# Order of the second block's projection: decay, rate, gate and latent columns first, r, k and v last

## The edit

The pieces are numbered in the new order, and every engine follows it. ScalarE takes the squares and the root of the latent norm before it makes the copies of the first r piece's second half and what follows; VectorE rotates the key part and scales the latents before its loop over r, k, v. The low-rank products still wait for the last value of `raw_taken` (27), which VectorE's reduces of the last v chunk now give, and all sixteen sigmoids follow one another.

```diff
@@ order of the weight pieces
-        n_rkv = n_wo + 4 * PIECES
-        n_wag = n_rkv + 6 * PIECES
+        n_wag = n_wo + 4 * PIECES
         n_c = n_wag + PIECES
-        n_low = n_c + 3 * PIECES
+        n_rkv = n_c + 3 * PIECES
+        n_low = n_rkv + 6 * PIECES
...
@@ SyncE, loads
-            with sp.Fori(0, 6) as i:
-                chunk(n_rkv, w_in2, i * CH, CH, shift=i * PIECES)
-
             chunk(n_wag, w_in2, WAG_COL, 3 * P)
             for j in range(3):
                 chunk(n_c + PIECES * j, w_in2, CQ_COL + sum(C_WIDTH[:j]), C_WIDTH[j])
+            with sp.Fori(0, 6) as i:
+                chunk(n_rkv, w_in2, i * CH, CH, shift=i * PIECES)
...
@@ GpSimd, low parts
-            for n in range(n_wag, n_low):
+            for n in range(n_wag, n_rkv):
                 low(n)
+            lows(n_rkv, n_low)
...
@@ TensorE
-            def rkv_chunk(i, j, **kw):
+            wide_chunk(n_wag, 0, 3 * P, begin=taken(16, turn_x))
+            for j in range(3):
+                if j == 1:
+                    pe.wait_ge(xT_taken, 2 * 24)
+                elif j == 2:
+                    pe.wait_ge(act_took, ACT_RKV + 2)
+                tok_chunk(n_c + PIECES * j, 2 + (1 + j) % 2, C_WIDTH[j])
+
+            def rkv_chunk(i, j):
 
                 if not isinstance(i, int):
-                    pe.wait_ge(raw_taken, i * 8 + (4 * j - 4))
-                wide_chunk(n_rkv + PIECES * j, 4 * j, CH, more=i * (2 * PIECES), **kw)
-
-            rkv_chunk(0, 0, begin=taken(16, turn_x))
-            rkv_chunk(0, 1)
+                    pe.wait_ge(raw_taken, i * 8 + (4 * j - 1))
+                elif j == 0:
+                    pe.wait_ge(raw_taken, 3)
+                else:
+                    pe.wait_ge(act_took, ACT_RKV + 6)
+                wide_chunk(n_rkv + PIECES * j, 4 * j, CH, more=i * (2 * PIECES))
+
+            for j in range(2):
+                rkv_chunk(0, j)
             with pe.Fori(1, 3) as i:
                 for j in range(2):
                     rkv_chunk(i, j)
-            pe.wait_ge(raw_taken, 4 * 5)
-            wide_chunk(n_wag, 0, 3 * P)
-            for j in range(3):
-                if j < 2:
-                    pe.wait_ge(raw_taken, 4 * 6)
-                else:
-                    pe.wait_ge(act_took, ACT_RKV + 2)
-                tok_chunk(n_c + PIECES * j, 2 + (1 + j) % 2, C_WIDTH[j])
...
@@ ScalarE
-            take_split(hf2, 8, 16, 16, n_rkv, [col("attn_norm_g_2", k) for k in range(KT)])
+            take_split(hf2, 8, 16, 16, n_wag, [col("attn_norm_g_2", k) for k in range(KT)])
...
-            for c in range(6):
-                rest_then_next(n_rkv + PIECES * c, rest=c > 0)
-            rest_then_next(n_wag)
+            rest_then_next(n_wag, rest=False)
             for j in range(3):
-                rest_then_next(n_c + PIECES * j, following=j < 2)
+                rest_then_next(n_c + PIECES * j)
...
                                accum_out=cstat[:, j:j + 1]).then_inc(c_sq, 1)
+            act.wait_ge(c_var, 1)
+            sqrt_of(crstd, crstd).then_inc(c_rstd, 1)
+            for c in range(6):
+                rest_then_next(n_rkv + PIECES * c, following=c < 5)
...
-            for r in range(4):
-                low_rank_out(r)
-            act.wait_ge(c_var, 1)
-            sqrt_of(crstd, crstd).then_inc(c_rstd, 1)
-            for r in range(4, 8):
+            for r in range(8):
                 low_rank_out(r)
...
@@ VectorE: the loop over r, k, v moves behind the latent norm
-            with dve.Fori(0, 3) as i:
-                own.enter(i, 4)
...
             dve.wait_ge(piece_done, n_wag + PIECES)
             for f in range(3):
                 add_halves(RAW[:, f, 1:L + 1], f, raw_taken)
-            dve.wait_ge(raw_taken, RAW_C)
+            dve.wait_ge(raw_taken, 3)
...
                 dve.tensor_scalar(CQ[:, j, :], CQ[:, j, :], crstd[:, j:j + 1], None, ALU.mult).then_inc(c_normed, 1)
+
+            with dve.Fori(0, 3) as i:
+                own.enter(i, 4)
+                for j in range(2):
+                    dve.wait_ge(piece_done, i * (2 * PIECES) + (n_rkv + PIECES * (j + 1)))
+                    for f in range(4):
+                        add_halves(RAW[:, f, 1:L + 1], 4 * j + f, raw_taken)
+                    dve.wait_ge(raw_taken, i * 8 + (4 * (j + 1) + 3))
...
+                own.leave(3)
```

More of the change, by code:

```diff
@@ L505, in width_of @@
                 return P
-            if n_c <= n < n_low:
+            if n_c <= n < n_rkv:
                 return C_WIDTH[(n - n_c) // PIECES]
@@ L2001, in _ @@
                 dve.tensor_scalar(CQ[:, j, :], CQ[:, j, :], crstd[:, j:j + 1], None, ALU.mult).then_inc(c_normed, 1)
+            with dve.Fori(0, 3) as i:
[5 more added lines that the diff above has]
+                    dve.wait_ge(raw_taken, i * 8 + (4 * (j + 1) + 3))
+                    own.link(dve.tensor_tensor(SH, RAW[:, :, 0:L], RAW[:, :, 1:L + 1], ALU.subtract))
+                    for f in range(4):
+                        last = dve.scalar_tensor_tensor(out=RKV[:, ds(8 * i + (4 * j + f), 1), :].rearrange("p o n -> p (o n)"),
+                                                        in0=SH[:, f, :], scalar=cols[:, ds(8 * i + (mu0 + 4 * j + f), 1)],
+                                                        in1=RAW[:, f, 1:L + 1], op0=ALU.mult, op1=ALU.add)
+                    own.link(last)
+                own.leave(3)
             R_, K_, V_ = RKV[:, 0:8], RKV[:, 8:16], RKV[:, 16:24]
```

## What the kernel has to compute

```python
def second_block(x, ...):
    h = rms_norm(x, attn_norm_g[l])
    proj = h @ w_in[l]
    shifted = token_shift(proj[..., :RWKV_SHIFT_DIM], rwkv_mu[l])
    h_r, h_k, h_v, h_w, h_a, h_g = _split(shifted, IN_SPLITS[:6])     # 3 x 1024, 64, 64, 160 columns
    c_q, c_kv, k_pe = _split(proj[..., RWKV_SHIFT_DIM:], IN_SPLITS[6:])  # 512, 512, 64 columns
    y_rwkv = rwkv7_mixer(h_r, h_k, h_v, h_w, h_a, h_g, ...)
    y_mla = mla_mixer(c_q, c_kv, k_pe, positions, ...)
    ...

# rwkv7_mixer begins with
    w_log = -jax.nn.softplus(-(w0 + jnp.tanh(h_w) @ w2)) - 0.5      # decay
    a = jax.nn.sigmoid(a0 + h_a @ a2)                                # rate
    g = jax.nn.sigmoid(h_g) @ g2                                     # gate
    kk = (k * k_k).reshape(hd)
# mla_mixer begins with
    q = (rms_norm(c_q, q_norm_g) @ w_uq) ...
    q_pe = apply_rope(q[..., QK_NOPE:], positions)
    kv = (rms_norm(c_kv, kv_norm_g) @ w_ukv) ...
```

## The kernel as it stood

| what | before |
|---|---|
| median of three runs | 2032.02 us |
| the three runs | 2027.43, 2032.02, 2035.02 us |
| profiled execution, its own time | 2036.01 us |
| its span | 2034.3 us |
| mean granted TensorE clock | 0.97 |
| TensorE busy | 1913.7 us, 94% |
| GpSimd busy | 1325.4 us, 65% |
| ScalarE busy | 811.4 us, 40% |
| VectorE busy | 883.2 us, 43% |

### One profiled run, no edit

How to read it: one execution, slowest core, us unless ns; L and a number is a source line. 1 busy time by engine, 2 the same in 40 slices (tenths; PEclk the granted TensorE clock), 3 DMA queues, 4 the chain that set the end, 5 groups by cost and what they waited for, 6 DMA issues and landing times.

```text
span 2034.3 us, 32434 instructions
## 1 busy us (share of the span) xinstructions
PE 1913.7 (94%) x13007; PEld 1588.0 (78%) x13007; DVE 883.2 (43%) x1117; ACT 811.4 (40%) x1088; POOL 1325.4 (65%) x671
## 2 busy tenths in 40 slices
PE   5779999999989899997999999999999999999997
PEld 2177788788757788897779877888888888888886
DVE  0035750062162254533854350575544555832323
ACT  2044444444443443344422344344333333343333
POOL 0075888888517859894343378588888888844442
PEclk9689999999999999998999989999999999999999
DMA  8943555555684535563200135455555555555553
GB/s 340 410 143 125 167 186 192 185 187 188 214 318 145 186 124 186 166 178 120 68 23 4 40 130 191 148 186 185 187 185 185 186 183 186 186 200 187 191 201 124
DMA packets 161587, 352.64 MB, mean 173 GB/s; under 512 B 6175, under 2 KB 18861, under 8 KB 154829
## 3 DMA queue, kind: packets, MB, share of 16 engines
q1 hardware_dynamic: 160589, 346.94, 50.9%
q10 hardware_dynamic: 896, 4.20, 0.5%
HBM read 349.02 MB, written 2.10 MB: 173 GB/s over the span
## 4 chain that ended last, share of the span: by engine, by line
PE 56%; POOL 22%; issue 15%; DMA 4%; ACT 1%; DVE 1%; POOLq 0%; DVEq 0%; SPq 0%; ACTq 0%
POOL WL L541 22%; PE bank L884 20%; PE bank L886 10%; PE bank L1181 5%; PE bank L838 5%; PE bank L840 5%; PE bank L839 5%; DMA WR<-in_w_ada 3%; PE bank L1101 1%; PE bank L1111 1%; PE bank L895 1%; PE bank L1144 1%; DMA WR<-in_w_in 0%; PE bank L916 0%; PE bank L917 0%
## 5 line engine op out<-in xcount | busy, mean ns | idle before, releaser
L541 POOL TENSOR_TENSOR WL<-WR,WH 128x1024 fp32r<-128x1024 f32 (+2 forms) x510 | 1229.7, 2419 | 530.8 <-ACT WH L1396 529.2
L1396 ACT ACTIVATE WH<-WR 128x1024 fp32r<-128x1024 f32 (+2 forms) x554 | 577.4, 1047 | 836.1 <-PE bank L840 460.8
L884 PE MATMUL bank<-HX,WH 128*128 128x512 f32 x1840 | 651.5, 399 | 6.2 <-POOL WL L541 4.8
L886 PE MATMUL bank<-HX,WL 128*128 128x256 f32 x1840 | 516.6, 281 | 0.0
L884 PEld LDWEIGHTS bank<-HX,WH 128*128 128x128 f32 x1840 | 345.7, 188 | 92.9 <-issue 5.7
L886 PEld LDWEIGHTS bank<-HX,WL 128*128 128x128 f32 x1840 | 347.6, 189 | 0.0
L838 PE MATMUL bank<-WH,HX 128*128 128x512 f32 (+2 forms) x864 | 335.6, 388 | 12.1 <-POOL WL L541 6.3
L840 PE MATMUL bank<-WH,HX 128*128 128x512 f32 (+2 forms) x864 | 333.0, 385 | 0.0
L839 PE MATMUL bank<-WL,HX 128*128 128x512 f32 (+2 forms) x864 | 333.0, 385 | 0.0
L838 PEld LDWEIGHTS bank<-WH,HX 128*128 128x128 f32 x864 | 164.1, 190 | 45.5 <-issue 11.4
L840 PEld LDWEIGHTS bank<-WH,HX 128*128 128x128 f32 x864 | 163.9, 190 | 30.9
(11 more groups left out here) (288 smaller groups left out, 1948.6 us busy)
## 6 DMA issues: line engine op xcount, KB each, us to landing
WR<-in_w_in SPq DMA_DIRECT2D x97, 1024.0 KB, 4.9
WR<-in_w_ada SPq DMA_DIRECT2D x48, 1024.0 KB, 7.9
WR<-in_ffn_w_gate SPq DMA_DIRECT2D x44, 1024.0 KB, 5.2
WR<-in_ffn_w_up SPq DMA_DIRECT2D x44, 1024.0 KB, 5.1
WR<-in_ffn_w_down SPq DMA_DIRECT2D x44, 1024.0 KB, 5.0
WR<-in_w_out SPq DMA_DIRECT2D x32, 1024.0 KB, 5.1
WR<-in_w_in SPq DMA_DIRECT2D x12, 768.0 KB, 4.4
WR<-in_mla_w_ukv SPq DMA_DIRECT2D x4, 1024.0 KB, 6.3
```

Source lines behind the costliest of these rows:

```text
L541: eng.tensor_tensor(half(WL, n % NSLOT, *w), half(WR, n % NSLOT, *w), half(WH, nth(n) % 2, *w), ALU.subtract).then_inc(ready, 1)
L884: pe.matmul(bank[:, :].rearrange("p (h n) -> p h n", h=2), wh[:, k, o], HX[:, :, kk, :], start=kk == 0, stop=False, skip_group_check=True)
L886: last = pe.matmul(bank[:, 0:L], wl[:, k, o], HX[:, 0, kk, :], start=False, stop=kk == KT - 1, skip_group_check=True)
L1396: act.activation(half(WH, nth(n) % 2, *w), half(WR, n % NSLOT, *w), ACT.Copy).then_inc(hi_ready, 1)
```

## On the chip

Change in run time: -0.36%.

| what | before | after |
|---|---|---|
| median | 2026.7 us (16 executions) | 2022.57 us (16 executions) |
| lowest to highest | 2024.09 to 2035.02 us | 2016.0 to 2029.05 us |
| ratio after / before, 95% interval | | 0.9964 [0.9948, 0.998] |
| profiled execution, its own time | 2036.01 us | 2021.87 us |
| its span | 2034.3 us | 2020.0 us |

The change is faster by 2 to 5 parts in a thousand: 4.1 us by the two medians, 7.3 us by the ratio (0.0036 x 2026.7). The spans of the two profiled executions lie 14.3 us apart, which is more than the change is worth: the profiled execution of the kernel before, at 2036.01 us, is slower than all sixteen of the others.

What follows compares the result with a forecast made beforehand. It took TensorE as the bound, with one exposed hand-over: 924.3 + 2.5 + 0.9 + 1.3 + 3.03 + 3.04 gave 935.1 against 938.07, so 3 us off 2032: 2029 us, range 2023 to 2035.

Steps and rivals of the forecast that it cites:

- the base that it started from: Time of the whole kernel before, taken as 2032 us, from which the forecast took 3 us.
- the shorter hand-over: Between projection and transposes: copies, squares, root and one or two table loads leave; TensorE goes on at 935.1 against 938.07.
- The new wait: Ahead of the low-rank matmuls, which need all eight banks: they wait for VectorE's four last v reduces, 2.5 us.
- nothing behind should take the gain back: Behind the hand-over: VectorE's and GpSimd's decay work starts as much earlier, so the 3 us should stay.
- the better of the two cases: In the hand-over: the table is loaded while ScalarE waits, for a gain of 4.3 us instead of 3.
- ahead of it the same matmuls run in another order: Ahead of the hand-over: ScalarE's weight splits come near their time, with up to 1 us of TensorE time lost.
- The way to slower that the forecast named: Third r piece: rotation and variance stretch beside GpSimd's splits, the root comes late, splits starve TensorE 8 us; 2037 us.

## Afterwards

### Why the prediction was right and wrong

The forecast was 3 us less, 2029 us, with a range of 2023 to 2035 us and 90% for a change within 0.5%. The change is faster, by 0.36% (ratio 0.9964, interval 0.9948 to 0.998), at 2022.57 us, just outside the range. Of the 6.4 us between forecast and median, 5.3 are the base that it started from and 1.1 the size of the change.

**The main cause of the gain is the latent norm's new place beside r, k, v**, as forecast, but only one of the ways by which it acted was forecast. With the norm alone put back behind the projection, all else in the new order, the time was 0.9991 [0.9968, 1.0014] of the kernel before. From the first matmul of the projection to the first gate matmul both profiles of the kernel before have 561.2 us, the one with the norm put back has 560.5, and the two of the change have 555.6 and 555.8: 4.9 of 5.6 us go with the norm. They are 2.8 us of hand-over (14.7 to 11.9), 1.9 us of projection (207.7 to 205.8) and 1.9 us between the second attention and the gate matmuls, less 1.6 us that the first up-projection took longer.

**The forecast way, the shorter hand-over, is there.** The forecast named the squares, the root and the table loads between the end of the projection and the transposes; in the profiles that stretch went from 13.8 to 11.9 us. In the kernel that lets the decay's low-rank products start ahead of VectorE's last reduces it was 7.6 us and the time 0.9966 [0.9942, 0.999] of the kernel before. In one set the means of the times fell in the order of the hand-over: 2028.1, 2024.6 and 2021.1 us for 14.7, 11.9 and 7.6 us (medians 2025.67, 2024.39 and 2021.33). Neither step is clear of noise (3.5 us each, give or take 4.5 and 4.4, 95%); both together are, 7.0 us, give or take 4.6. How much of the time of the change itself is the hand-over isn't shown.

**The new wait was right in size, its consequence was missed.** The forecast put 2.5 us for VectorE's reduces ahead of the low-rank products; it was 2.62. But it took the products and the sigmoids at their old durations, for 10.8 us in all, or 9.5 with the table load hidden, as it was. With TensorE standing for 2.6 us the granted clock fell to 1.2 GHz (0.68 on average over the low-rank products, against 1.00 in the projection), the products took 5.41 us and not 3.72, and the sigmoids, which wait for them, ended at 11.9. The first up-projection behind it took 8.75 us and not 7.17. So "nothing behind should take the gain back" failed in this profile: 1.6 of the 1.9 us were given back right there, to the clock. Whether that belongs to the change is less sure. With the norm put back the products were as slow (5.26 us) and the up-projection took 7.17 us; and the kernel before, profiled once with extra copies far behind this stretch, took 8.92 us for it with the old hand-over of 13.8 us. TensorE: Matmul & The Clock Gate of the Trainium skill, in the section "What's actually happening", describes a clock that is halved when TensorE is idle; the traces here show both levels and the fall behind the idle stretch.

**The table load was hidden**, the better of the two cases that the forecast allowed: it was taken at 913.02, while ScalarE waited. ScalarE: Activation LUTs of the Trainium skill, in the section "What ACT_TABLE_LOAD costs", puts 2.66 us on every switch, 1.28 for the load and 1.38 for a drain. The load agrees with 1.28 us here; the drain does not show: with the norm put back, the sigmoids started at 935.89 behind a load that began at 934.60. What was measured decides, and a load cost 1.3 us.

**The step of the mechanism that failed was "ahead of it the same matmuls run in another order", with up to 1 us lost.** The projection became 1.6 us shorter. The norm delayed ScalarE's split of the third r piece, TensorE was short of it once, for 0.4 us at 800 us by the starts of its matmuls (736 ns where a pair takes 353), and the pairs behind it ran at 347 ns and not 353. Over the 352 pairs that were left of r, k and v, 6.6 ns each are 2.3 us, more than the starvation cost. With the norm put back TensorE wasn't starved there, and the pairs stayed at 353 ns. In the old order, with three pauses in which unread copies on ScalarE starved TensorE, the level changed at each of the three gaps, 347 to 353 to 347 to 353 ns. So a starvation can change the level, either way, and the gain in the projection is luck as far as the forecast goes, not a merit of the order. It came in all three profiles that have the norm beside r, k and v. Why the pairs have two levels stays open.

**The way to slower that the forecast named did occur, at a twentieth of its size.** It was that VectorE's rotation stretches beside GpSimd's subtractions, the root comes late and the third r piece's split is held up, for 8 us. Four small multiplies of the rotation took 3.76 us beside GpSimd where they take 0.5 us alone, ScalarE waited 1.93 us for the mean, and TensorE was short of weights for 0.4 us.

**Most of the 14.3 us between the two profiles is not shown to be the change.** 9.1 us are the gate and up stage, 1408 pairs at 353 or 347 ns. The kernel before with three long pauses had the short stage (495.3 us), and the changed kernel with the low-rank products parted had the long one (504.4 us), as had the one with the norm put back, so it follows neither the old nor the new order. The profiled execution of the kernel before took 2036.01 us, 9.3 us above the median of its sixteen; its 35 executions in a later set fall into two groups with medians 8.9 us apart, and both of its profiled executions, with 504.4 us in this stage, stand with the upper one. That fits a stage which takes the one or the other length by the execution, but the executions without a profile don't show it. Another 3.7 us lie between the second attention and that stage, where the granted clock was 0.98, 0.98 and 0.93 in three stretches of 100 us before, and 1.00, 0.97 and 0.98 after. Four profiles of the old order have 279.4 to 279.6 us there, and the fifth, with extra copies only behind it, 276.0; the new order has 275.9 three times, and 277.7 with the norm put back. Whether the change has a part in it is open.

**The base was too high and the range too narrow**, and this is the step that put the time outside the range. 3 us were taken from 2032.02 us, the median of three executions, which were 2027.43, 2032.02 and 2035.02. Sixteen gave 2026.7 us, and in a later set the same program took 2019.16 to 2042.27 us. A sum of 3 us less from there is 2023.7 us, 1.1 us from what was measured. The forecast did say that 3 us are less than the three times differ among themselves, but drew the range around their middle.

What stays open: how the 4 to 7 us of the timed executions divide. Up to the second attention the profile accounts for 1.9 us, up to the first gate matmul for 5.6. In a second set the change was 0.9982 [0.9958, 1.0006], an interval that still holds no gain at all. Whether the changed kernel starts its gate and up stage at 347 ns more often than the kernel before was seen in two profiles of each only (2 of 2 against 0 of 2).

### What to carry to other kernels

Take small serial work of a slow engine (a square, a root, a table load) out of the hand-over between two TensorE stages and put it beside matmuls that don't need it; its worth is the shortening of TensorE's idle stretch, less what the clock takes if it still falls behind the idle stretch that is left (1.6 of 1.9 us in the profile here). Where products wait for several banks, part the wait so that the banks that are free are used first: that took another 4.3 us off the hand-over here (11.9 to 7.6 us). Before a forecast of less than half a per cent, look at how far executions of one program lie apart and take the middle of many as the base: three executions gave 2032.0 us here and sixteen 2026.7. Two profiles that differ by more than the sum of the changed stretches are compared stage by stage first.

### What the runs showed of the hardware

A pair of one 512- and one 256-column matmul with a weight load each, back to back at a granted clock of 1.00, ran at one of two cadences, 346.7 or 353.3 ns. The level held for hundreds of pairs. Within a run of such pairs it changed only where TensorE had restarted or hitched: at all three gaps of the kernel in which unread copies on ScalarE starved TensorE three times, and at a 0.1 us hitch in the one with such copies in the feed-forward stage. It also differed from one run of pairs to the next with no wait in between: in the changed kernel ten pairs of the narrow chunk took 3.47 us (starts 737.83 to 741.30), and the r pairs behind 47 us of latent matmuls took 353 ns each. Over the 1408 pairs of gate and up that is 9 us, 0.45% of the kernel. The section "Back-to-back issue gap" of the page TensorE: Matmul & The Clock Gate of the Trainium skill gives N/2.4 + 2.5 ns for a matmul by itself; by it the pair would take 325 ns, an estimate; both measured levels lie above it. The same section has 131 ns for a 512-column matmul in a steady stream; here one took 0.23 to 0.24 us from its start to the next matmul's (1500.20 to 1500.43 after, 1500.18 to 1500.42 before), so that rate wasn't reached.

At the lower clock a pair took 640 ns: behind the first gap of the kernel with long pauses, 4.28 us of idling, these are TensorE's next starts.

```profile
760.08 0.63 PE L884 MATMUL bank<-HX,WH 128*128 128x512 f32 x1
760.51 0.41 PE L886 MATMUL bank<-HX,WL 128*128 128x256 f32 x1
760.72 0.63 PE L884 MATMUL bank<-HX,WH 128*128 128x512 f32 x1
```

ScalarE's 6.5 us of extra copies among its splits of r, in the old order, cost TensorE nothing: the next split began at 752.93 us, GpSimd stood 1.73 us, and TensorE still had pieces. In the changed kernel the latent norm, ahead of the third r piece, held that split up by some 5 us (796.98 us, against 791.54 with the norm put back) and cost TensorE 0.4 us.

Four VectorE multiplies of 128x32 took 3.76 us while GpSimd subtracted tiles of 128x1024, and 0.49 to 0.50 us while it stood.
